# Token groups of 32 with four heads per gather, x and weights loaded in parts, and the second group's projection ahead of the first queries

## The edit

The own 64 tokens are split into two groups of 32. A gather step serves 32 tokens x 4 heads, so steps 0 to 31 belong to the first group and 32 to 63 to the second. Output projection, norms, queries, scores and weighted rows work on four quarters of the partitions (32 rows each), each with a quarter of the columns. The second group's output projection runs between the first group's norm steps and ahead of its queries; its norm on VectorE stands ahead of the first top-16 search. At the start x's first block and the first weights come in halves, V follows each block's transposes, and finished chunks of x are signalled one by one. The second and the last query weights, the keys and ln1 are loaded at other places of the queue. The first group's last norm and stores happen in the middle of the second group's gathers.

```diff
+TOKENS = 32
+QUARTERS = P // TOKENS
+WIDE = D // QUARTERS
+HALF_WIDE = WIDE // 2
...
-WARM_MATMULS, WARM_COLUMNS = 16, 128
-WARM_IN_X = 6
-WARM_IN_NORM = 10
+WARM_MATMULS, WARM_COLUMNS = 13, 128
+WARM_IN_STATS = 8
...
-            load_x(0)
+            load(x_in[:, 0, 0:512], x_rolled[0:P, 0:512], x_left_loaded)
+            load(x_in[:, 0, 512:D], x_rolled[0:P, 512:D], x_loaded[0])
+            load(early[:, :], early_in, early_loaded)
+            load_vb(0, vb_left_loaded)
             load_x(1)
-            load_w("VB")
+            load_vb(1, w_loaded["VB"])
             load_x(2)
+            load_w("KB")
             load_x(3)
-            load_w("KB")
...
             load_wq(0)
+
+            produced(sp, ("S", 1))
+            load(keys_sb[0], keys[0], keys_loaded[0])
             load_wq(1)
...
-            produced(sp, ("out",))
-            load(keys_sb, keys, keys_loaded)
+            evacuated(sp, ("sgu",))
+            evacuated(sp, ("pool",))
+            load_wq(3)
+
+            sp.wait_ge(late_out_done, 1)
+            load(keys_sb[1], keys[1], keys_loaded[1])
             load(spread_ln2, rows_ln2_in, rows_ln2_loaded)
...
-            transposed_x(0)
-            warm(WARM_IN_X)
-            transposed_x(1)
-            by_token(("V", 0), "VB", 0, GROUP)
-            transposed_x(2)
-            by_token(("V", 1), "VB", 1, GROUP)
-            transposed_x(3)
-            by_token(("V", 2), "VB", 2, GROUP)
+            for tb in range(TB - 1):
+                transposed_x(tb)
+                by_token(("V", tb), "VB", tb, GROUP)
...
+            def out_chunk(ps, th, c, first=False, end=False):
+                for r in range(QUARTERS):
+                    last = nc.tensor.matmul(ps[rows(r), 0:WIDE], mixT[:, c, rows(th)],
+                                            w_out_sb[:, c, r * WIDE:(r + 1) * WIDE], start=first, stop=end)
+                return last
...
+            out_alpha(ps, 0)
+            evacuated(pe, ("PVB",))
+            out_chunk(ps, 0, 2)
+            close(("out", 0), out_chunk(ps, 0, 3, end=True))
...
+            for c in range(2):
+                out_chunk(late_out_ps, 1, c, c == 0)
+            swap_stats(0, 1)
+            for c in range(2, 6):
+                out_chunk(late_out_ps, 1, c)
+            transposed_x1(0)
+            for c in range(6, DC):
+                out_chunk(late_out_ps, 1, c)
+            out_alpha(late_out_ps, 1, end=True).then_inc(late_out_done, 1)
...
+                    if u == 0 and j == 1:
+                        swap_stats(1, 1)
+                    evacuated(pe, ("x1T", th, j))
+                    for r in range(QUARTERS):
+                        for h in range(QUARTERS):
+                            last = nc.tensor.matmul(ps[rows(h), 0:2 * P], x1T[th][:, j, r, :],
+                                                    wq_sb[:, 2 * quad + h // 2, 2 * r + j, h % 2, :],
+                                                    start=(j + r == 0), stop=(j + r == QUARTERS))
...
+                for r in range(QUARTERS):
+                    at = D + i * 512 + r * HALF_WIDE
+                    last = nc.tensor.matmul(y_of[2 * s // STEPS][rows(r), i, :], diag[:, s % DIAGS, :],
+                                            ring[:, s % RING, at:at + HALF_WIDE], start=False,
+                                            stop=(s % (STEPS // 2) == STEPS // 2 - 1))
...
+            dve.wait_ge(late_out_done, 1)
+            first_norm(1, late_out_ps)
+            route_low(0)
+            route_high(0)
             gates(0)
```

More of the change, by code:

```diff
@@ L334, in w_view, with store @@
             return w_place[:, at:at + DC * width].rearrange("p (c n) -> p c n", c=DC)
+        def store(eng, th, half):
+            rows = slice(CHUNK * half, CHUNK * (half + 1))
+            eng.dma_start(out[th, rows, :], x1_quarters[th][rows, :]).then_inc(stored, 16)
         block = ctx.enter_context(nc.Block())
@@ L538, in _, with rows @@
                                                 start=(b == 0), stop=(b == TB - 1))
-            close(last)
-            ps = open_job(("out",))
+            close(("PVB",), last)
             pe.wait_ge(w_out_loaded, 16)
             pe.wait_ge(alpha_set, 1)
-            for mixer, chunks in ((("pool",), (0, 1)), (("PVC",), (4, 5)), (("sgu",), (6, 7)), (("PVB",), (2, 3))):
+            def rows(r):
+                return slice(TOKENS * r, TOKENS * (r + 1))
+            def out_chunk(ps, th, c, first=False, end=False):
[3 more added lines that the diff above has]
+                return last
@@ new lines, in out_alpha @@
+            def out_alpha(ps, th, end=False):
+                at = T - CHUNK + TOKENS * th
+                for j in range(2):
+                    for r in range(QUARTERS):
+                        last = nc.tensor.matmul(ps[rows(r), j * P:(j + 1) * P], xT[:, 2 * r + j, at:at + TOKENS],
+                                                alpha_ident, start=False, stop=end and j == 1)
+                return last
+            ps = open_job(("out", 0))
+            for mixer, chunks in ((("pool",), (0, 1)), (("PVC",), (4, 5)), (("sgu",), (6, 7))):
@@ L546, in _ @@
                 evacuated(pe, mixer)
                 for c in chunks:
[L548 to L554, removed]
@@ L555, in _ @@
-            close(last)
-            def swap_stats(n, norm):
-                pe.wait_ge(stats_ready, n + 1)
[L560 to L567, removed]
-                nc.tensor.matmul(y_ps[:, 0:P], ident, ident, start=True, stop=True)
@@ L586, in queries @@
-            def queries(hp):
-                ps = open_job(("q", hp))
-                pe.wait_ge(wq_loaded[hp], 16)
-                for c in range(DC):
-                    evacuated(pe, ("x1T", c // 4))
-                    for half in range(2):
-                        last = nc.tensor.matmul(ps[CHUNK * half:CHUNK * (half + 1), 0:2 * P], x1T[:, c, :],
-                                                wq_sb[:, hp, c, half, :], start=(c == 0), stop=(c == DC - 1))
-                close(last)
@@ L615, in ln2_rows @@
[L615 to L626 removed]
+                    out_chunk(ps, 0, c, c == 0)
@@ new lines, in transposed_x1 @@
+            def transposed_x1(th):
+                pe.wait_ge(x1_ready, th + 1)
+                for j in range(2):
+                    ps = open_job(("x1T", th, j))
+                    close(("x1T", th, j), nc.tensor.transpose(ps[:, 0:P], x1_quarters[th][:, j * P:(j + 1) * P], ident))
+            for c in range(2):
[4 more added lines that the diff above has]
+            transposed_x1(0)
@@ new lines, in transposed_queries, with key_scores @@
+            def transposed_queries(u):
+                ps = open_job(("qT", u))
+                evacuated(pe, ("q", u))
+                for z in range(2):
+                    last = nc.tensor.transpose(ps[:, z * P:(z + 1) * P], q_tok[:, u, z * P:(z + 1) * P], ident)
+                close(("qT", u), last)
+            def key_scores(u):
+                ps = open_job(("sc", u))
+                pe.wait_ge(keys_loaded[u % 2], 16)
+                evacuated(pe, ("qT", u))
+                for z in range(2):
+                    for h in range(QUARTERS):
+                        last = nc.tensor.matmul(ps[rows(h), z * NKEYS:(z + 1) * NKEYS], q_sb[:, u % 2, z, rows(h)],
+                                                keys_sb[u % 2][:, h * 2 + z, :], start=True, stop=True)
+                close(("sc", u), last)
@@ new lines, in ln2_rows, with start_y @@
+            def ln2_rows():
+                ps = open_job(("ln2",))
+                pe.wait_ge(rows_ln2_loaded, 16)
+                close(("ln2",), nc.tensor.matmul(ps, spread_ln2[:, LN2_AT["quarters"]], spread_ln2[:, LN2_AT["ln2"]],
+                                                 start=True, stop=True))
+            def start_y(th):
+                pe.wait_ge(alpha4_set, 1)
+                for i in range(2):
+                    for r in range(QUARTERS):
+                        nc.tensor.matmul(y_of[th][rows(r), i, :], alpha_ident4[rows(r), :],
+                                         x1_quarters[th][rows(r), i * HALF_WIDE:(i + 1) * HALF_WIDE],
@@ L639, in step @@
                 weighted_rows(s, 1).then_inc(y_done, 1)
-            for what, hp in ROUTING:
-                if what == "y":
-                    if hp < 0:
-                        start_y()
-                    else:
-                        step(hp)
-                    continue
-                {"q": queries, "qT": transposed_queries, "sc": key_scores, "x1": whole_rows, "ln2": ln2_rows}[what](hp)
+            queries(0)
+            transposed_queries(0)
+            key_scores(0)
+            whole_rows(0)
+            transposed_x1(1)
+            queries(2)
+            whole_rows(1)
+            ln2_rows()
+            start_y(0)
+            queries(1)
+            step(0)
+            step(1)
+            queries(3)
+            transposed_queries(1)
+            key_scores(1)
+            step(2)
```

(70 more changed lines are left out.)

461 lines of the change are left out of this document (256 added, 205 removed).

## What the kernel has to compute

```python
x = layer_norm(x, ln_in_g, ln_in_b)
mix = hybrid_mixer(x, ...)            # h = x @ w_in; pooling, chunk attention (B),
                                      # window attention (C), gated unit (D);
                                      # concatenate(...) @ w_out
x = layer_norm(ALPHA * x + mix, ln1_g, ln1_b)

q = (x @ w_q).reshape(n_tok, 8, 2, 128)              # 8 heads
sc = einsum('thzd,hznd->thzn', q, sub_keys)          # 128 keys per half
top_v, top_i = top_k(sc, 16)                         # 16 + 16 -> 256 candidates
best_s, pos = top_k(cand_s, 16); gate = softmax(best_s)
hidden = einsum('pd,pkd->pk', x, expert_u[idx])      # idx: 8 * 16 experts per token
y = einsum('pk,pkd->pd', gate * gelu(hidden), expert_v[idx])
x = layer_norm(ALPHA * x + y, ln2_g, ln2_b)
```

## Where the time went without the edit

| | |
|---|---|
| device time, median of 3 runs | 306.35 us (306.06, 306.35, 307.2) |
| span of the profiled execution, slowest core | 304.2 us (all cores 299.5 to 304.2) |
| PE, DVE, ACT, POOL busy | 68%, 56%, 17%, 28% of the span |
| DMA | 93.20 MB, mean 306 GB/s |
| of it by the gathers' queue | 67.11 MB |
| chain that ended last | DMA 54%, PE 30%, DVE 8%, issue 5% |

### Its profile

One profiled execution on the slowest core, in us unless ns is written; L12 is line 12 of the kernel. 1 busy time (PEld: TensorE's weight loads), 2 busy tenths in 40 slices (PEclk: granted clock), 3 DMA queues, 4 the chain that ended last, 5 costly groups with the idle time before them and its releaser, 6 DMA issues.

```text
span 304.2 us, 3231 instructions; the slowest of 8 cores (299.5 to 304.2 us)
## 1 busy us (share of the span) xinstructions
PE 207.6 (68%) x1179; PEld 117.7 (39%) x1179; DVE 171.0 (56%) x461; ACT 52.5 (17%) x146; POOL 85.3 (28%) x90
## 2 busy tenths in 40 slices
PE   8599999999889651845652474566074665666972
PEld 8598448586736321312221232222031222222651
DVE  0882000740458489855469885557987464454563
ACT  1242000670034122100011210002211000000021
POOL 2000300400017220653231175332148223325200
PEclk9689999999999996795555588555579555555697
DMA  7999999994859999999999999999999999999961
GB/s 146 315 344 319 331 348 325 324 344 168 212 205 285 303 319 343 333 336 325 327 345 326 340 331 326 312 346 331 336 336 329 340 335 331 335 345 324 334 266 34
DMA packets 12147, 93.20 MB, mean 306 GB/s; under 512 B 1378, under 2 KB 1506, under 8 KB 2660
## 3 DMA queue, kind: packets, MB, share of 16 engines
q0 software_dynamic: 9520, 67.11, 65.7%
q1 hardware_dynamic: 2388, 25.61, 26.3%
q10 hardware_dynamic: 224, 0.28, 0.3%
HBM read 92.73 MB, written 0.26 MB: 306 GB/s over the span
## 4 chain that ended last, share of the span: by engine, by line
DMA 54%; PE 30%; DVE 8%; issue 5%; ACT 1%; POOL 1%; ACTq 0%
DMA w_place<-in_experts,expert 51%; PE psum L419 6%; PE psum L412 6%; PE psum L632 5%; PE psum L549 2%; DMA q_place<-in_x_rolled 2%; PE psum L402 2%; PE psum L461 2%; PE psum L593 1%; DVE diag L1034 1%; PE psum L425 1%; PE psum L568 1%; POOL w_place L1126 1%; DVE o_place L1024 1%; PE psum L652 1%
## 5 line engine op out<-in xcount | busy, mean ns | idle before, releaser
L632 PE MATMUL psum<-w_place,diag 128*64 128x256 f32 x512 | 103.5, 551 | 82.3 <-DVE diag L1034 82.3
L1126 POOL DMA_INDIRECT w_place<-in_experts,expert x67 | 77.0, 1150 | 147.6 <-PE psum L632 110.8
L1024 DVE SCALAR_TENSOR_TENSOR o_place<-w_place,x 128x1024 f32<-128x1024 f32 x64 | 78.3, 1223 | 49.1 <-DMA w_place<-in_experts,expert 48.9
L632 PEld LDWEIGHTS psum<-w_place,diag 128*64 128x64 f32 x512 | 42.7, 188 | 140.1 <-DVE diag L1034 120.6
L764 ACT ACTIVATE active<-hidden 128x1 f32<-128x1 f32 x64 | 13.0, 203 | 153.3 <-DVE o_place L1024 153.3
L1034 DVE TENSOR_SCALAR diag<-ident,active,gate 128x64 f32<-128x64 f32 x64 | 28.3, 442 | 17.4 <-ACT active L764 17.4
L412 PE MATMUL psum<-w_place,x_place 128*128 128x256 f32 (+1 forms) x80 | 19.8, 402 | 0.0
L419 PE MATMUL psum<-x_place,w_place 128*128 128x128 f32 (+1 forms) x80 | 19.7, 403 | 0.0
L412 PEld LDWEIGHTS psum<-w_place,x_place 128*128 128x128 f32 x80 | 15.0, 192 | 3.7 <-issue 0.2
L593 PE MATMUL psum<-q_place,o_place 128*64 128x256 f32 x128 | 14.3, 380 | 0.5 <-ACT o_place L680 0.5
L419 PEld LDWEIGHTS psum<-x_place,w_place 128*128 128x128 f32 x80 | 11.4, 191 | 7.3 <-issue 7.3
(11 more groups left out here) (157 smaller groups left out, 170.2 us busy)
## 6 DMA issues: line engine op xcount, KB each, us to landing
q_place<-in_wq SPq DMA_DIRECT2D x4, 2048.0 KB, 51.2
o_place<-in_w_out SPq DMA_DIRECT2D x1, 4096.0 KB, 47.9
w_place<-in_w_in SPq DMA_DIRECT2D x1, 3072.0 KB, 23.9
w_place<-in_w_in SPq DMA_DIRECT2D x2, 1536.0 KB, 34.1
q_place<-in_x_rolled SPq DMA_DIRECT2D x4, 512.0 KB, 10.0
w_place<-in_w_in SPq DMA_DIRECT2D x2, 1024.0 KB, 13.4
q_place<-in_late SPq DMA_DIRECT2D x1, 1317.5 KB, 28.0
w_place<-in_experts,expert POOLq DMA_INDIRECT x67, 20.4
```

What stands on the lines that cost most here:

```text
L632: last = nc.tensor.matmul(y_halves[CHUNK * half:CHUNK * (half + 1), i, :], diag[:, s % DIAGS, :], ring[:, s % RING, at:at + 256], start=Fa ...
L1024: nc.vector.scalar_tensor_tensor(out=products[:, s % 2, :], in0=ring[:, s % RING, 0:D], scalar=1.0, in1=x1[:, :], op0=ALU.mult, op1=ALU.mu ...
L1126: return nc.gpsimd.indirect_dma_start(out=out, out_offset=None, in_=experts, element_offset=first, in_offset=bass.IndirectOffsetOnAxis(ap= ...
```

## Timing with the edit

New time over old: 1.0177, so slower.

The changed kernel took 312.11 us (median of 4 executions, 310.28 to 312.69) against 306.43 us (306.06 to 307.2): ratio 1.0177, 95% interval 1.0149 to 1.0205. It was forecast to be 8 us faster and is almost 6 us slower. In some executions two or more cores of a die run about 10 us longer at a lower clock; those executions and cores are left out of the times and means here, which leaves few executions of some experiments, so means over the other cores stand beside the times.

A forecast was written before the change was run, and what follows sets the result against it. TensorE's chain was taken to bound the kernel up to the first expert gather, the DMA engines after it. Front -3.5, middle -3.5, tail -1 and gathers 0 summed to -8 us: 298.3 us, range 295.0 to 302.0.

The forecast's parts named there:

- From the first gather the same 205 us of transfers should follow: Gather part: the 64 gathers (67.11 MB) are unchanged, so 205 us of DMA transfers follow the first gather, issued at 90.96 us.
- Front: Start up to the first gather: V behind each block's transposes replaces idle matmuls, x in halves; about -3.5 us.
- the terms named (2.56 + 0.7): Start of the kernel: 2.56 us of idle matmuls replaced by V, and first statistics ending some 0.7 us sooner.
- Middle: Output projection to queries: half the columns on four column groups, less added work ahead of the queries; about -3.5 us.
- the strongest counter-case of the forecast: Four-column-group matmuls do not overlap: +4 us each for out, query and late projection, ending at 309 us; slower overall given 0.03.
- the 3.9 us forecast: Output projection: 6.80 us falls to 3.4 us and half of the alpha part goes; about -3.9 us.
- +0.4 was forecast: Between output projection and queries: second group's last two chunks and alpha +0.9 us, narrower norm operations -0.5 us.
- Tail: Behind the last gather: norm operations and last matmuls on half the columns, stores halved; about -1 us.
- The last query weights did not collide with gathers, so 0: Weight loads: the last query weights now travel while DMA is partly idle, without colliding with gathers; 0 us.

## Looking back

### Why the prediction was wrong

The forecast was 298.3 us, 8 us faster; 312.11 us were measured, against 306.43.

**"From the first gather the same 205 us of transfers should follow": the step that failed.** The bytes and the rate are indeed unchanged (67.11 MB; at 140 to 270 us core 3 moves 335 GB/s against 336 before). But a full DMA share is no property of the gathers: it holds only while the eight-deep ring is refilled in time, and refilling hangs on a chain of VectorE's dot, ScalarE's gelu, VectorE's diagonal and TensorE's sum. The change put the second group's transposes, a projection and the copies of its rows into the in-order streams of TensorE and ScalarE ahead of step 0, and another projection between steps 1 and 2. In the profiled changed kernel the gelu of step 0 ran at 110.9 us, and the DMA moved 57 GB/s at 130 to 140 us in place of the 338 of the kernel before. The slowest core took 221.8 us from its first gather to the end, where the slowest of the kernel before took 216.0. This is the main cause of the slowdown. It was shown by moving that work alone: with the second group's work behind the first four steps the kernel took 302.55 us, 1.0026 of the kernel before, in executions beside which the unaltered change took 308.0 us and the kernel before 301.5; with the work spread behind steps 10, 12 and 14 it took 299.81 us (one execution) and the DMA hole was gone, and the stretch from the first gather to the end went from 218.9 to 213.2 us in the mean, against 212.9 before.

**The bank wait inside that cause.** The changed order also makes a transpose of the second group wait 4.0 us for the PSUM bank of the first scores, because six banks go round in job order. Towards the end of the wait TensorE's granted clock falls to 0.50, on core 5 for some 7 us, and there the projection that follows takes 6.02 us where it takes 3.66 without the wait: 6.4 us in all ahead of step 0. With only the wait taken away, by a swap of two jobs, cores 4 to 7 were back at 213.3 us from the first gather to the end (216.6 with the wait, 212.8 before), with a full DMA. Cores 0 to 3 went from 221.1 to 216.8 only, against 213.0 before, with DMA shares down to 0.41 at 120 to 130 us, and as the slowest core sets the time, the kernel still took 306.36 us. There TensorE's records also stall for 0.7 to 3.7 us in all while the first gathers are issued, in the kernel before too; what stalls them stays open. Moving the second group's work behind the first four steps helped on either half of the chip, though a bank wait of 2.85 us stayed: 214.5 us on cores 0 to 3 and 212.5 on cores 4 to 7. So on cores 4 to 7 taking away either the wait or the projection was enough; on cores 0 to 3 only the moved work was.

**Front (V directly behind each block's transposes, in place of idle matmuls), forecast -3.5 us: mis-sized, 0 at the full clock and +3.3 in the comparison itself.** In the compared profiles the output projection began at 69.0 us in the mean over the cores, against 65.7 before, since TensorE was granted 0.81 in stretches between 24 and 68 us on every core; the first gather came at 86.2 against 85.8 us, so the 7 us forecast for front and middle together were not there. When both kernels ran again, at a clock of 1.00 in that stretch, the projection began at 64.7 against 64.9 us and the first gather came 2.4 us earlier, which the middle accounts for; the changed kernel was as much slower (308.0 against 301.5 us), so the lower clock is not the cause of the slowdown. What was wrong in the sum: the terms named (2.56 + 0.7) give 3.3 and not 3.5, and the filler of idle matmuls was counted as replaced by V's 3.46 us; but V has to be computed in either order, and only the filler itself (1.5 to 2.6 us) can go. Core 3 of both kernels, run side by side, where the clock is full in both (start us, length us; first the kernel before, then the changed one):

```profile
9.07 1.06 PE L402 MATMUL psum<-ident,q_place 128*128 128x128 f32 x8 [1.99 <-DVE q_place L827]
...
24.84 7.03 PE L419 MATMUL psum<-x_place,w_place 128*128 128x512 f32 x16
31.80 5.38 PE L461 MATMUL psum<-w_place,x_place 128*64 128x384 f32 x32
```

```profile
8.19 1.04 PE L450 MATMUL psum<-ident,q_place 128*128 128x128 f32 x8
...
11.84 1.99 PE L467 MATMUL psum<-w_place,x_place 128*128 128x256 f32 x8 [0.38 <-DMA w_place<-in_w_in]
...
23.21 5.32 PE L474 MATMUL psum<-x_place,w_place 128*128 128x384 f32 x16
28.37 1.04 PE L450 MATMUL psum<-ident,q_place 128*128 128x128 f32 x8
29.52 2.43 PE L498 MATMUL psum<-x_place,w_place 128*128 128x128 f32 x16
31.88 5.38 PE L521 MATMUL psum<-w_place,x_place 128*64 128x384 f32 x32
```

The start is 0.9 us earlier and the filler is gone, but each V now waits for the copies of its own block's transposes, V of block 0 for its weights (0.38 us), and K in two parts takes 5.32 + 2.43 against 7.03 us. The query projection of the mixers begins at 31.88 us against 31.80. (With the front's order alone put back and the new loads kept, the first gather came 1.9 us later, with a dip of the clock to 0.77 to 0.89 at 10 to 25 us on five of six cores. How much of the 1.9 us is the dip was not separated.)

**Middle (output projection and queries of 32 tokens, on four quarters of the partitions), forecast -3.5 us: right in its mechanism, -2.5.** On the same core, from the start of the output projection to the end of the first scores, 18.2 us (64.29 to 82.53) became 15.7 (64.46 to 80.19). Four groups of 32 rows do overlap: a chunk of the projection takes 0.44 us, (67.07 - 64.46) / 6, against 0.84, (70.98 - 64.29) / 8, for the wider form, so the strongest counter-case of the forecast, that they don't, is refuted. (By its own terms, -8 + 12, that case gives 310 us and not the 309 stated; the measured 312 us came about in another way.) The projection with its alpha part gained about the 3.9 us forecast: 7.9 us before, about 3.9 now (an estimate: to 67.51 us, and two chunks of 0.44). From there to the first query it is 5.5 us against 4.5, +1.0 where +0.4 was forecast, and the statistics' matmul inside the queries costs 0.4 us that the sum lacked.

**Tail (last norm on half the columns), forecast -1 us: -0.7, and taken back.** From the first statistics to the end of the last shift it is 2.9 us against 3.6 on core 3. But the idle matmuls ahead of the last two steps (16 records) take 3.7 us in its chain against 2.0 us in that of the kernel before's first profile, and the rows behind them start 1.4 us after the last diagonal is done.

**"The last query weights did not collide with gathers, so 0":** nothing in the traces speaks against it; no run tried it alone.

The prediction called 90.96 us the first gather; that is the second, and the first one of that core is at 88.21. This changed no term.

### What to carry to other kernels

A saturated DMA queue behind a ring of buffers is a promise that somebody refills it: for each piece of work that moves ahead of the first consumers, find the last time at which the ring's next free buffer must be back, and walk that buffer's chain through every in-order engine. Here twelve gathers of 3.2 us last 38 us, and the thirteenth was issued 36.3 us behind the first in the kernel before (full DMA), 43.9 in the changed one (the hole), 39.9 with the second group behind the first four steps (a small hole) and 33.9 with it behind steps 10 to 14 (full). Work of a later group belongs where the ring is full again, not where its inputs are first ready; and where PSUM banks go round in job order, an early job can wait for the slowest reader of the bank six jobs back, and pay for the idle time once more at the lower clock behind it. Where the slowest core sets the time, a cure has to be read core by core: the swap of two jobs cured four cores and hardly moved the time. An order that removes a filler saves the filler and no more: the work put in its place was on the engine anyway.

### What the runs showed of the hardware

TensorE's granted clock has a third value beside 0.5 (1.2 GHz) and 1.0 (2.4 GHz) in these traces. In the first profile of the changed kernel all eight cores show stretches of 0.81 between 24 and 68 us, and work that takes 5.38 us at 1.00 takes 6.53 there; the same kernel run again later had 1.00 in that stretch. What made the difference stays open. The Trainium skill, "TensorE: Matmul & The Clock Gate", section "Seeing it yourself", describes a peak-current limit that takes a die to 13/16 of the clock when at least three of its cores run dense matmuls; 0.81 fits it, while here eight busy cores were mostly granted 1.00, and with the second group's work behind steps 10 to 14 cores 4 and 5 alone were at 0.81 for 66 us.

The clock also falls behind a wait. At 10 to 25 us, in the kernel before run again, three of eight cores are granted 0.89 to 0.90, and in the changed one, whose idle matmuls reach up to the first transposes, all have 1.00. Core 0 of the kernel before:

```profile
9.97 1.94 PE L402 MATMUL psum<-ident,q_place 128*128 128x128 f32 x8 [2.68 <-DVE q_place L827]
```

TensorE had idled 2.68 us, and eight transposes took 1.94 us where the core with the full clock took 1.06 behind an idle time of 1.99. With the 4.0 us for the scores' bank all eight cores of the changed kernel, run again, fell to 0.50 towards the end of the wait, for 3 to 7 us.

With the narrow column groups TensorE is busy for less of the gather part, and its clock is lower: at 140 to 270 us core 3 is granted 0.59 in the kernel before (70.8 us busy of 130) and 0.50 in the changed one (48.5 us busy). That costs nothing where DMA bounds the stretch (its share is 0.99 in both), but the idle matmuls at the end run at the lower clock.

On cores 0 to 3, TensorE's records stall when the first gathers are issued, in the kernel before and in all orders of the changed one: idle stretches that end for no reason that the profile shows add up to 0.3 to 3.7 us at 85 to 108 us there, and to none on cores 4 to 7. In the changed kernel, core 3, a projection that takes 3.7 us on core 5 without the wait, and 6.0 with it, takes over 10:

```profile
85.50 4.35 PE L674 MATMUL psum<-q_place,o_place 128*32 128x256 f32 x50
90.42 0.61 PE L674 MATMUL psum<-q_place,o_place 128*32 128x256 f32 x2 [0.57 <-issue]
91.90 0.59 PE L674 MATMUL psum<-q_place,o_place 128*32 128x256 f32 x2 [0.87 <-issue]
```

Core 5 has no such gap. Its cause wasn't tried; it makes cores 0 to 3 the late ones in the ninth gather (105.9 against 102.4 us in the changed kernel, with first gathers at 82.1 and 83.3), and so adds to the hole.
